# Linear attention computed between the input projection's panels, and three steps of the expert stage reordered

**Profile.** One profiled execution on the slowest core, in us unless ns is written; L12 is line 12 of the kernel. 1 busy time (PEld: TensorE's weight loads), 2 busy tenths in 40 slices (PEclk: granted clock), 3 DMA queues, 4 the chain that ended last, 5 costly groups with the idle time before them and its releaser, 6 DMA issues.

```text
span 2129.3 us, 31696 instructions
## 1 busy us (share of the span) xinstructions
PE 2033.7 (96%) x12110; PEld 1757.4 (83%) x12110; DVE 1479.8 (69%) x2244; ACT 1016.9 (48%) x1701; POOL 19.6 (1%) x41
## 2 busy tenths in 40 slices
PE   6999999999999999999996789999999999999998
PEld 4698888888887798888885679999999988888886
DVE  3578668587667588768586878888877774755554
ACT  5362323237666562323235766445555563544443
POOL 0100000000000000000001000000000000000000
PEclk9999999999999999999998999999999997999999
DMA  7857445432111146447653207775365542355552
GB/s 294 327 183 236 144 159 167 151 116 85 60 60 60 59 159 218 140 156 259 237 157 79 75 21 247 247 265 184 119 195 178 163 154 81 119 185 191 181 193 92
DMA packets 254662, 340.40 MB, mean 160 GB/s; under 512 B 24407, under 2 KB 233138, under 8 KB 251458
## 3 DMA queue, kind: packets, MB, share of 16 engines
q1 hardware_dynamic: 254530, 338.60, 48.0%
HBM read 337.52 MB, written 1.05 MB: 159 GB/s over the span
## 4 chain that ended last, share of the span: by engine, by line
PE 79%; DVE 9%; ACT 7%; issue 4%; DMA 0%; DVEq 0%; POOL 0%; ACTq 0%; SPq 0%
PE bank L1670 24%; PE bank L1671 23%; PE bank L1672 23%; PE bank L2453 4%; DVE w_lo L2521 1%; ACT p_raw L1294 1%; ACT w_hi L947 1%; ACT p_raw L1282 1%; DVE p_all L3027 1%; DVE norm L2547 1%; PE bank L1741 1%; PE bank L1722 1%; ACT norm L1039 1%; ACT mp_raw L1460 1%; DVE neg_max L3036 1%
## 5 line engine op out<-in xcount | busy, mean ns | idle before, releaser
L2521 DVE TENSOR_TENSOR w_lo<-w_raw,w_hi 128x1024 fp32r<-128x1024 f32 x443 | 540.4, 1222 | 124.6 <-ACT w_hi L1626 85.2
L947 ACT ACTIVATE w_hi<-w_raw 128x1024 fp32r<-128x1024 f32 x350 | 367.8, 1053 | 380.6 <-PE bank L1672 372.5
L1670 PE MATMUL bank<-h_hi,w_hi 128*128 128x512 f32 (+3 forms) x1360 | 466.4, 343 | 17.7 <-DVE h_lo L2557 10.0
L1671 PE MATMUL bank<-h_lo,w_hi 128*128 128x512 f32 (+3 forms) x1360 | 459.5, 338 | 0.0
L1672 PE MATMUL bank<-h_hi,w_lo 128*128 128x512 f32 (+3 forms) x1360 | 459.3, 338 | 0.0
L1670 PE MATMUL bank<-g_hi,w_hi 128*128 128x256 f32 (+1 forms) x1216 | 403.4, 332 | 6.8 <-DVE g_lo L3081 3.6
L1671 PE MATMUL bank<-g_lo,w_hi 128*128 128x256 f32 (+1 forms) x1216 | 399.5, 328 | 0.0
L1672 PE MATMUL bank<-g_hi,w_lo 128*128 128x256 f32 (+1 forms) x1216 | 399.3, 328 | 0.0
L1670 PEld LDWEIGHTS bank<-h_hi,w_hi 128*128 128x128 f32 x1360 | 257.1, 189 | 57.7 <-issue 17.5
L1672 PEld LDWEIGHTS bank<-h_hi,w_lo 128*128 128x128 f32 x1360 | 257.1, 189 | 27.6
L1671 PEld LDWEIGHTS bank<-h_lo,w_hi 128*128 128x128 f32 x1360 | 257.4, 189 | 26.8 <-issue 0.6
(11 more groups left out here) (473 smaller groups left out, 2914.9 us busy)
## 6 DMA issues: line engine op xcount, KB each, us to landing
w_raw<-in_mlp_w SPq DMA_DIRECT2D x128, 1024.0 KB, 5.6
mod_raw<-in_mod_w SPq DMA_DIRECT2D x96, 768.0 KB, 4.7
first_raw<-in_mod_w SPq DMA_DIRECT2D x24, 1024.0 KB, 5.4
w_raw<-in_w_expert_gate SPq DMA_DIRECT2D x32, 512.0 KB, 4.0
w_raw<-in_w_expert_up SPq DMA_DIRECT2D x32, 512.0 KB, 5.0
w_raw<-in_w_expert_down SPq DMA_DIRECT2D x16, 1024.0 KB, 4.9
w_raw<-in_diff_w_qkv SPq DMA_DIRECT2D x12, 1024.0 KB, 5.2
w_raw<-in_fourier_w SPq DMA_DIRECT2D x8, 1024.0 KB, 7.3
```

The source lines that it names most:

```text
L947: act.activation(split_panel(W_hi[n % RING], n), raw_panel(n), ACT.Copy).then_inc(s("w_hi"), 1)
L1670: pe.matmul(dst, w_hi, r_hi, start=start, stop=False)
L1671: pe.matmul(dst, w_hi, r_lo, start=False, stop=False)
L2521: dve.tensor_tensor(split_panel(W_lo[n % RING], n), raw_panel(n), split_panel(W_hi[n % RING], n).bitcast(F32), ALU.subtract).then_inc(s("p ...
```

**Timings so far.**

| | us |
|---|---|
| median of 3 runs | 2132.88 (2131.27 to 2133.03) |
| profiled execution | 2130.97 |
| its span | 2129.3 |
| PE (TensorE) busy | 2033.7 (96%) |
| DVE (VectorE) busy | 1479.8 (69%) |
| ACT (ScalarE) busy | 1016.9 (48%) |

**Computes.**

```python
proj = rmsnorm(h, norm_mix_w) @ w_in
pool_v, q, k, v, r, g_lr = jnp.split(proj, SPLIT_POINTS, axis=-1)
y_pool = pool_mixer(pool_v, pool_w, pool_scale)      # windows 2, 4, 8, 16
# gated linear attention
log_a = jax.nn.log_sigmoid(g_lr @ w_gate_up + b_gate) / GATE_NORMALIZER
b = jnp.cumsum(gh, axis=3)                           # gh: log_a by head and chunk
q_t = qh * jnp.exp(b)
k_t = kh * jnp.exp(-b)
k_end = kh * jnp.exp(b_last - b)
scores = jnp.where(causal, jnp.einsum('bhncd,bhnsd->bhncs', q_t, k_t), 0.0)
o_intra = jnp.einsum('bhncs,bhnsv->bhncv', scores, vh)
dS = jnp.einsum('bhncd,bhncv->bhndv', k_end, vh)
# S_start: S = decay * S + dS, from chunk to chunk
o_inter = jnp.einsum('bhncd,bhndv->bhncv', q_t, S_start)
o = o_intra + o_inter
o = o * lax.rsqrt(jnp.mean(o * o, axis=-1, keepdims=True) + EPS) * gla_norm_w
y_gla = o * jax.nn.silu(r)
h = h + jnp.concatenate([y_pool, y_gla], axis=-1) @ w_out
h = h + hier_moe(rmsnorm(h, norm_ffn_w), ...)        # 16 experts, each dense
out = rmsnorm(h, final_norm_w)[:, N_META:]
```

**Change tried.** The order of input panels puts the values ahead of queries and keys. Turned values, turned keys, scores, states, head outputs and pool products are issued between panels, after panels 6, 9, 9, 10, 13 and 15 (from 0). A tile `qs` holds the scaled queries in one half of the partitions and the masked scores in the other; `vs` holds states and values in the matching halves, so that one product of 128 rows gives both terms of a head's output, now with tokens on partitions. Squares are summed along the free axis on ScalarE, the root is taken of 8 numbers per partition, and VectorE scales the heads, which TensorE then turns back. `Y_hi` lies over the unused half of the tile of the residual, and `Y_lo` gets a place of its own. ScalarE evaluates Silu once on two numbers after the router. The last expert's rows are turned in the midst of the products of the expert before. The final norm takes its root and its scaling for each half of the tokens by itself.

```diff
-WIN_ORDER = [16, 4, 5, 6, 7, 8, 9, 10, 11, 0, 1, 2, 3, 12, 13, 14, 15]
+WIN_ORDER = [16, 8, 9, 10, 11, 4, 5, 6, 7, 0, 1, 2, 3, 12, 13, 14, 15]
...
+        Y_hi = sb("Y_hi", [P, KT, TOK], F32R, over=at["x"])[:, :, LAT:TOK]
+        r_silu = proj[:, R_AT:R_AT + 4, META:]
...
+        Y_lo = sb("Y_lo", [P, KT, LAT], F32R)
+        e_neg = sb("e_neg", [P, 2, LAT], over=second_work)
...
+        qs = [sb(f"qs{j}", [P, 2, 4, CHUNK]) for j in range(2)]
...
+        vs = [sb(f"vs{j}", [P, 2, 4, P]) for j in range(2)]
...
+            for j in range(2):
+                pool.wait_ge(s("sc_in"), j + 1)
+                masked = qs[j][row_half(j), :, :, :].rearrange("p i n c -> p (i n) c")
+                pool.affine_select(out=masked, in_=masked, compare_op=ALU.is_ge, fill=0.0, base=0,
+                                   pattern=[[0, 8], [1, CHUNK]], channel_multiplier=-1).then_inc(s("sc_masked"), 1)
...
+                    if i == 5:
+                        decays()
+                    if i == 7:
+                        turned_values()
                     if i == 10:
-                        turned_values()
+                        turned_keys()
                     if i == 14:
-                        turned_keys()
+                        head_squares()
+                    if i == 16:
+                        pool_rows()
...
+            def decays():
...
                     ps = mix_tile("turn_v", i)
-                    if i < 4:
-                        act.activation(v_rows[:, i, :, :].rearrange("p n c -> p (n c)"), ps[0:CHUNK, :], ACT.Copy).then_inc(s("v_rows"), 1)
-                    else:
-                        act.activation(v_rows_m[:, :, :].rearrange("p n c -> p (n c)"), ps[0:META, :], ACT.Copy).then_inc(s("v_rows"), 1)
+                    for j in range(2):
+                        act.activation(vs[j][row_half(j), i, :, :].rearrange("p n c -> p (n c)"), ps[row_half(j), :],
+                                       ACT.Copy).then_inc(s("v_rows"), 1)
+                ps = mix_tile("turn_v", 2)
+                act.activation(v_rows_m[:, :, :].rearrange("p n c -> p (n c)"), ps[0:META, :], ACT.Copy).then_inc(s("v_rows"), 1)
...
+                ps = mix_tile("turn_k", 0)
+                act.activation(k_rows[:, :, :, :].rearrange("p i n c -> p (i n c)"), ps[:, 0:6 * HALF], ACT.Copy).then_inc(s("k_rows"), 1)
+                ps = mix_tile("turn_k", 1)
+                act.activation(k_rows_m[:, :, :].rearrange("p i c -> p (i c)"), ps[0:META, 0:2 * P], ACT.Copy).then_inc(s("k_rows"), 1)
+                ps = mix_tile("score", 0)
+                act.wait_ge(s("qk_t"), 2)
...
+                    act.activation(qs[j][row_half(j), :, :, :].rearrange("p i n c -> p (i n c)"), ps[row_half(j), :],
+                                   ACT.Copy).then_inc(s("sc_in"), 1)
...
+            def head_squares():
+                for t in range(2):
+                    ps = mix_tile("out", t)
+                    for h in range(GLA_HEADS):
+                        ins = act.activation(o_square[:, t, h, :], ps[:, h * P:(h + 1) * P], ACT.Square, accum_out=o_ss[:, t, h:h + 1])
+                    ins.then_inc(s("o_norm"), 1)
+                act.wait_ge(s("o_norm"), 2)
+                act.activation(o_ss[:, :, :], o_ss[:, :, :], ACT.Sqrt, bias=eps[:, 0:1], scale=1.0 / P).then_inc(s("o_norm"), 1)
...
+            def pool_rows():
                 for i in range(2):
                     ps = mix_tile("pool", i)
                     for g in range(2):
-                        ins = act.activation(y_f[:, 2 * i + g, :], ps[:, g * LAT:(g + 1) * LAT], ACT.Identity,
+                        ins = act.activation(Y_hi[:, 2 * i + g, :], ps[:, g * LAT:(g + 1) * LAT], ACT.Identity,
...
-                    ins.then_inc(s("pool_in"), 1)
...
+                    ins.then_inc(s("y_hi"), 1)
...
+                    act.wait_ge(s("proj"), 15 + 2 * i)
+                    pair = slice(2 * i, 2 * i + 2)
+                    act.activation(r_silu[:, pair, :], r_silu[:, pair, :], ACT.Silu).then_inc(s("r_silu"), 1)
...
+            def mixer_rest():
                 for i in range(2):
                     pair = slice(2 * i, 2 * i + 2)
...
+                    act.wait_ge(s("y_gla"), i + 1)
                     act.activation(Y_hi[:, 4 + 2 * i:6 + 2 * i, :], y_f[:, pair, :], ACT.Copy).then_inc(s("y_hi"), 1)
...
+            act.activation(e_silu[:, 0, 0:2], eps[:, :], ACT.Silu).then_inc(s("route_exp"), 1)
+            act.wait_ge(s("route_exp"), 3)
...
+                act.wait_ge(s("row_step"), 2 * tt + 1)
+                act.activation(row_scale[:, tt:tt + 1], row_sums[:, 0, tt:tt + 1], ACT.Sqrt, bias=eps[:, 0:1],
+                               scale=1.0 / D).then_inc(s("row_root"), 1)
...
+            def turned(dst, src, one, j):
+
+                return pe.transpose(dst, src, one) if j else pe.matmul(dst, src, one, start=True, stop=True)
...
+            def scores():
+
+                pe.wait_ge(s("qk_t"), 2)
+                ps = mix_tile("score", 0)
+                for i in range(2):
+                    for j in range(2):
+                        for n in range(4):
+                            c = slice(n * CHUNK, (n + 1) * CHUNK)
+                            at_n = (4 * i + n) * CHUNK
+                            ins = pe.matmul(ps[row_half(j), at_n:at_n + CHUNK], k_t[key_half(j), i, c], qs[j][key_half(j), i, n, :],
+                                            start=True, stop=True)
+                done(ins)
+
+            def states():
+
+                pe.wait_ge(s("v_rows"), 5)
+                pe.wait_ge(s("k_rows"), 2)
+                for i in range(2):
+                    ps = mix_tile("state", i)
...
+                        for j in range(2):
+                            keys = k_rows_m[:, i, key_half(j)] if n == 0 else k_rows[row_half(j), i, n - 1, :]
+                            values = v_rows_m[:, 2 * i + j, :] if n == 0 else vs[j][row_half(j), i, n - 1, :]
+                            ins = pe.matmul(ps[key_half(j), n * P:(n + 1) * P], keys, values, start=True, stop=True)
+                    done(ins)
+
+            def head_outputs():
+
+                pe.wait_ge(s("sc_masked"), 2)
+                pe.wait_ge(s("states"), 16)
+                for t in range(2):
+                    ps = mix_tile("out", t)
+                    for h in range(GLA_HEADS):
+                        i, j = h // 2, h % 2
+                        for half in range(2):
+                            ins = pe.matmul(ps[half * CHUNK:(half + 1) * CHUNK, h * P:(h + 1) * P], qs[j][:, i, 2 * t + half, :],
+                                            vs[j][:, i, 2 * t + half, :], start=True, stop=True)
+                    done(ins)
...
+            def pool_products():
...
+            def turned_heads():
+
+                pe.wait_ge(s("o_rows"), 2)
                 for i in range(2):
-                    ps = mix_tile("score", i)
+                    ps = mix_tile("turn_o", i)
                     for j in range(2):
-                        for n in range(4):
...
+                        for t in range(2):
+                            ins = pe.transpose(ps[:, j * LAT + t * P:j * LAT + (t + 1) * P], o_rows2[:, t, 2 * i + j, :], ident[:, :])
                     done(ins)
...
+                if i == 6:
+                    turned_values()
+                if i == 9:
+                    turned_keys()
+                    scores()
                 if i == 10:
-                    turned_values()
-                if i == 14:
-                    turned_keys()
-            mixer_rest()
+                    states()
+                if i == 13:
+                    head_outputs()
+                if i == 15:
+                    pool_products()
+            turned_heads()
             p0, t0 = PLAN.at["wout"]["panel"], PLAN.at["wout"]["tile"]
 
-            first_products([p0, p0 + 1, p0 + 2], t0, Y_hi, Y_lo, slice(0, LAT),
-                           lambda k: pe.wait_ge(s("y_lo"), max(1, k // 2)))
+            first_products([p0, p0 + 1, p0 + 2], t0, Y_hi, Y_lo, slice(0, LAT), lambda k: pe.wait_ge(s("y_lo"), k // 2 + 1))
...
+                    if x == EXPERTS - 2 and k == 0:
+                        turn_hidden(x + 1)
...
-                turn_hidden(x)
+                if x < EXPERTS - 1:
+                    turn_hidden(x)
...
-            def gated_qk():
...
+            def gated_queries():
+
+                dve.wait_ge(s("e_end"), 1)
+                dve.wait_ge(s("proj"), 7)
                 for j in range(2):
-                    dve.memset(q_pad[j][:, :, :], 0.0).then_inc(s("mask"), 1)
-                dve.wait_ge(s("mask"), 4)
-                dve.wait_ge(s("e_end"), 1)
-                dve.wait_ge(s("proj"), 5)
+                    half = key_half(j)
+                    ins = dve.scalar_tensor_tensor(qs[j][half, :, :, :].rearrange("p i n c -> p i (n c)"), proj[half, Q_AT:Q_AT + 2, META:],
```

(166 more changed lines are left out.)

128 lines of the change are left out of this document (29 added, 99 removed).

**Outcome.** The kernel now needs 1.6% less time.

The kernel after takes 2099.41 us (median of 4 runs, 2097.01 to 2101.56), beside 2132.95 us for the kernel before on the same chip. The ratio is 0.9842, with a 95% interval of 0.983 to 0.9854, which is 31 to 36 us less. The profiled execution took 2099.84 us, with a span of 2098.1 us.

The account below looks back on a forecast made before the run. The prediction took TensorE to be bound by waits behind the last input panel. Its terms, 2132.9 - 26 (mixer) - 1.5 (output products) + 3.5 (late low parts) - 2.8 (tail), gave 2106 us, between 2099 and 2114.

Parts of the forecast that it names:

- TensorE is bound by waits behind the last input panel: From the last input panel at 1776.80 us to the first output product, claimed as 39.2 us of waits, with slower pace within.
- The mixer goes between panels, 39.2 us end, and 13 us of TensorE's work remain: Pool, scores, states, head outputs and turning move between input panels; 13 us of TensorE's work stay, so 26 us go.
- The first output product starts at 1816.03 us: End of the chain of waits behind the last input panel, claimed to come 39.2 us after 1776.80 us.
- The first output products, slow before, give 1.5 us: Output products behind the heads' norm, slow in the kernel before, were to save 1.5 us.
- TensorE waits 3.5 us for late low parts, as VectorE's load grows: Input panels: 16 state steps, pooling and head scaling on VectorE, panels split only three ahead, were to cost 3.5 us.
- The way to the slow side, every panel after the tenth stalled and at the slow pace, 2136 us: Six panels of 3 us doubled and 15 us of waits would end at 2136 us; chance of slower 0.01.
- The tail gives 2.8 us, the early table load nothing: Kernel's end: turning last rows earlier saves 1.41 us, two last scalings under products 1.4 us; early table load counted as nothing.

**Why the prediction was right, and where its terms were off.**

The prediction was 2106 us, between 2099 and 2114 us, against 2132.9 us before; measured were 2099.4 us. The direction held, and so did the main step: TensorE's waits and its slow pace (a granted clock of 0.50, the lower of two levels) after the last input panel are gone. The granted clock is 1.00 in all of the stretch behind the last panel, which was at 0.77 before. The gain was 33.5 us where the prediction had 27, and it lies in the range by 0.4 us; two of the four executions took less than 2099 us. That it lies there is in part luck, as errors of 9.8 us to one side met one of 4.3 us to the other (below).

The main cause of the gain is the head outputs: 18.7 us of TensorE in the kernel before, 1.9 us in the kernel after, 16.8 of the 29.7 us by which the stretch from the first input product to the first expert product is shorter. The kernel before multiplied scores by values (64 rows) and states by queries (128 rows) in turns, 64 instructions with 128 columns held, most of them at the slow pace. Putting scores and queries, and values and states, into the two halves of one tile halves the instructions, removes the turns and holds 64 columns; putting them between panels keeps them at full pace. The steps can be told apart. Grouping the 64 instructions by rows, in the kernel before, gave 13.0 us and took 5.1 us off the kernel by itself. Half of them at the same 0.225 us are 7.2 us, an estimate. With 64 columns held, and still at the slow pace behind the last panel, they took 3.7 us, and between panels 1.9 us.

The second cause is the heads' norm. Cutting the two reciprocals of 3.35 us to 0.17 us in the kernel before took off 6.3 us by the medians and 4.7 us in the trace; in the new form there is one of 0.2 us, over 8 numbers per partition.

The prediction gave the gain to the new places. With all of the mixer issued after the last panel again, but in its new form, the kernel still took 2107.6 us; so, once the form is new, the places are worth 8 us. The tail alone, put on the kernel before, gave 2.9 us. The other 22 us are the form with the new order of columns and decays, 2 us of them in the input stage (58.9 us to the last panel's end in that run, 60.8 us before). These shares hold in this order only. The old form put between panels was not run. By the rows of the kernel before it might have given some 17 us, an estimate: the 5.8 us of waits, and 11.4 us of slow pace, if it stayed at full pace there and no new waits came. So form and place overlap, and "the form gave 22, the place 8" is not a split that holds the other way round.

By kind of time the 29.7 us are, as estimated from the same rows: 9.5 us of waits (5.8 behind the last panel, 3.7 in the input stage), some 11 us of slow pace (head outputs 18.7 less 64 x 0.18 us, sums of squares 1.5, output products 2.7), and some 9 us of work that is less even at full pace.

Point by point:

- *TensorE is bound by waits behind the last input panel.* This was true of 5.8 of the 39.2 us. In the other 33.4 us TensorE was busy, at a mean granted clock of 0.70 over the stretch. The prediction saw that the pace fell, from 0.36 to 0.62 us for a pair, but named it as a gain only for the first output products. Its 26 us hold the rest of it without saying so, as they are all of the stretch less the work that remains.
- *The mixer goes between panels, 39.2 us end, and 13 us of TensorE's work remain.* The balance was right in sign, but two sizes were wrong. The first is the work that remains. It is 10.4 us, counted to the start of the instruction behind: turned values and keys 2.3 us more than before, scores 1.5, states 2.3, head outputs 1.9, pool 1.6, turned heads 0.8. The term that was mis-sized most is the head outputs, 4.5 us against 1.9 us. The prediction names no source for it; the only price it had seen was 0.36 us for a pair in the kernel before, and that was the price of a wide held tile and of the turns.
- *The first output product starts at 1816.03 us.* This is the second size, and it was a misreading. 36 of the 192 output products had already run from 1807.70 to 1813.16 us, while the heads' norm went on. The chain of waits doesn't show them, as it follows only what ended last. At full pace they are 4.3 us (36 x 0.12 us), so no more than 35 us of the 39.2 us could be called waiting or mixer.
- *The first output products, slow before, give 1.5 us.* The first 18 products after 1816.03 us took 0.21 us instead of 0.12 us, 1.6 us.
- *TensorE waits 3.5 us for late low parts, as VectorE's load grows.* This was wrong in sign. The kernel after waits 0.1 us for them, and the kernel before had waited 3.7 us. VectorE's larger load was spread in small portions, and each fits into what three panels ahead allow. The old waits came from portions in one piece: with the decays' exponentials back right behind the gates, the kernel took 2102.2 us instead of 2099.4 us, and TensorE waited 2.6 us again. The other old wait, 1.45 us, stood behind VectorE's memsets, key and query products in one go; that it went away by their spreading is argued from the order of the instructions and was not tried alone.
- *The way to the slow side, every panel after the tenth stalled and at the slow pace, 2136 us.* It didn't come: from the first input product on, TensorE waited 0.1 us for panels, at a granted clock of 1.00.
- *The tail gives 2.8 us, the early table load nothing.* The tail measured alone gave 2.9 us, with an interval of 0.6 to 4.7 us.

These add up. Predicted for the mixer's stage were -26 - 1.5 + 3.5 = -24 us. 2.6 us less work and 7.2 us for the waits (3.5 expected, 3.7 removed) make 9.8 us more, and the early output products 4.3 us less: -29.5 us, where the traces show -29.7 us.

**What to carry to other kernels.**

Two short products that are added, here one of 64 rows and one whose 64 rows were padded to 128, can become one of 128 rows when their operands are laid into the two halves of the same tiles; look first at what a short product costs per instruction in each order and with each operand held, before asking when it should run. When a helper stage is moved between weight panels, count for each engine the longest piece in one go against the panels split ahead: spread pieces cost at most 0.1 us here, and one function in the wrong place cost 2.7 us. A chain of waits hides work that is done beside it, so count the instructions in a gap before calling it idle, and read the busy time and the granted clock of a stretch before calling it bound by waits. When a change has a new form and a new place, the share of each depends on which is taken back first.

**What the runs showed of the hardware that was not expected.**

- An fp32 instruction of a small product took 0.06 us with 64 columns held and 128 streamed, 0.115 us with 128 held and 64 streamed, both of 128 rows at a granted clock of 1.00; the number of products and of rows was the same.
- Taking turns between products of 64 and of 128 rows cost about 0.17 us for each pair of instructions at a granted clock of 0.50 (0.31 us an instruction in turns, 0.225 us grouped), and 0.13 us at 1.00.
- In groups, at 0.50 and with 128 columns held, an instruction took 0.225 us whether it had 64 or 128 rows.
- The lower clock came after the last panel even with the new form put there: TensorE waited 4.8 us for the state steps, its granted clock was 0.50 behind that wait, and its head outputs took 3.7 us against 1.9 us between panels; from the last panel to 1813 us the mean was 0.91. Between panels, the same short products left it at 1.00.
- A reciprocal on VectorE took 3.35 us for 512 numbers per partition, where a product of two operands of that size took 0.69 us.
